# Eight-core retention and convolution layer: order of the first key and query projections, of the first loads, and of the output projection's waits

## Chip, cores and metric

The kernel runs on all 8 cores of one Trainium2 chip, each core with its own batch entries and no exchange between them. The time is the device time in microseconds (us) of the slowest core.

## What is computed

One layer over 2048 prompt tokens and 4 x 64 sample tokens per core (2304 tokens, model width 1024):

```
q, k, v, g, cb, cc, cx, gr, gc = split(x @ w_in)          # 11264 columns
q = rotary(q); k = rotary(k) / 16
o, S = retention(q, k, v, S0)                              # 4 heads, chunks of 64, carried state
r = (silu(g) * rms_norm(o)) @ w_ret_out
c = (cb * conv3(cc * cx)) @ w_conv_out
m = sigmoid(gr) * r + sigmoid(gc) * c
h = layer_norm(ALPHA * x + m @ w_o)
a, b = split(h @ w_up)
y = layer_norm(ALPHA * h + (silu(a) * b) @ w_down)         # outputs: y, S, last two rows of cc * cx
```

## The kernel before

The tokens are taken in three stages (s = 0, 1, 2) of 768; a stage has two token chunks of 384 (ci = 0, 1) and six row blocks of 128 (t = 0 to 5). Everything is written out by hand: the generator `steps()` yields one list of steps, and each of the five engine programs walks the same list and issues its own share of each step, with semaphores between the engines. So the order of `steps()` is the order on every engine. `Plan` walks the list once more and gives each step a PSUM bank (P0 to P7, handed out in the order in which they come free) and each weight block one of 12 places in SBUF.

**The start (stage 0, head 0).** The steps `QK` multiply x, transposed, with the key block ("K") or query block ("Q") of a head: two halves (hf), each 8 matmuls of 384 columns into one bank. After two halves comes `rope`, on VectorE: six elementwise operations (L999 to L1006) that turn the two banks with the cosines and sines in `cst` and free the banks. Before, the order is K and Q of chunk 0, then K and Q of chunk 1. Then come the `V0` steps: the values of head 0 for t = 0 to 5, first the lower half of the contraction (kh = 0, four matmuls into each of six banks), then the upper half (kh = 1) of all six. A `V0` step of kh = 0 needs a bank back from a rope. L761 is the first gate step behind them.

**The loads of the start.** ScalarE's queue loads the first key block in four pieces (`w_first`, fp32, into sb_RA; VectorE casts each, L1083). SyncE's (SP) queue loads chunk 0 of x in four pieces (`x_first`, into sb_mT; ScalarE casts each, L909); behind them the cosines of chunk 0 (L1288, 128 x 2 x 384 fp32), the identity for transposes (into sb_scr, cast to sb_idb at L1085, which stands ahead of the first rope on VectorE), a small table `vec`, a wait for the first query block, then the cosines of chunk 1, the mask and two small tables. GpSimd's (POOL) queue casts while it loads: it waits for piece 1 of `w_first`, writes a constant (L1260), then issues the query block (L1246), chunk 1 of x (L1250), and ten more weight blocks: V (two halves), G (two), K and Q of head 1, and so on, 128 x 2048 each. In the profile POOL's queue is q0 (software_dynamic), SP's is q1 and ScalarE's q10 (hardware_dynamic).

**The output projection.** In step `M` the gates and the two branch outputs are formed for eight blocks of 128 channels (c = 0 to 7); the last of each is `CO`, after which VectorE adds the parts into mT (L1155) and raises `merged`. Step `OUT` (L856) multiplies mT of one row block with w_o: two column halves (nh), each 8 matmuls, i.e. one for each channel block. Before, it waits at its start for channel block 7 of its token chunk. In the list O(3, 0), the first row block of chunk 1, stands directly behind the last `CO`.

```
yield from [gr6, gc6, O(0, 0), O(0, 1), r6, L(0), co6, O(1, 0), gr7, O(1, 1), L(1), gc7, O(2, 0), T(0), O(2, 1), r7, co7, L(2),
            O(3, 0), T(1), O(3, 1), O(4, 0), L(3), O(4, 1), T(2), ("next", s), L(4), O(5, 0), e0[0], O(5, 1), e0[1], e0[2], T(3), L(5),
```

O is an `OUT`, L the layer norm on VectorE (L1073, L1076), T the transpose of its result on TensorE (L863), e0 the first steps of the up projection (L873). After them come the rest of the up projection and the down projection (`DN`, L882).

Of the kernel before, what the change touches and what calls it, by code (L numbers as in the profile page):

```python
# [153 lines left out]
def chunk(t):  # L154
    return 0 if t < NT // 2 else 1
# [16 lines left out]
def steps():  # L172

    yield ("init",)
    for ci in range(2):
        for w in "KQ":
            yield ("QK", 0, 0, w, ci, 0)
            yield ("QK", 0, 0, w, ci, 1)
            yield ("rope", 0, 0, w, ci)
# [326 lines left out]
def build_program(cdec):  # L506
# [43 lines left out]
    with es:  # L550
# [93 lines left out]
        merged = signal("merged")  # L644
# [44 lines left out]
        def loaded(s, key):  # L689
            return w_in[plan.slot[s, key]].ev((s, key))  # L690
# [24 lines left out]
        def tensor_program(pe):  # L715
# [10 lines left out]
            for st in order:  # L726
# [120 lines left out]
                    mm.then_inc(full[plan.bank[st]], 1)  # L847
                elif k == "OUT":
                    _, s, t, nh = st
                    pe.wait_ge(*merged.ev((s, 7, chunk(t))))  # L850
                    ps = bank(st)
                    for kh in range(2):
                        pe.wait_ge(*loaded(s, ("O", nh, kh)))
                        wk = wv(s, ("O", nh, kh), 4)
                        for i in range(4):
                            mm = pe.do.matmul(ps[:, :], mT(4 * kh + i, t * 128, t * 128 + 128), wk(i), start=(kh == 0 and i == 0), stop=(kh == 1 and i == 3))  # L856
                    mm.then_inc(full[plan.bank[st]], 1)
                elif k == "HT":
# [371 lines left out]
        def pool_program(pool):  # L1230
            def load_weights(step):
                for s, key in plan.loads.get(step, []):
                    if (s, key) == (0, ("K", 0)):
                        continue
                    place = plan.slot[s, key]
                    if plan.slot_before[s, key]:
                        g = plan.slot_before[s, key]
                        pool.wait_ge(*made(("V", 0, 0, g[2]) if g[0] == "V0" else g))
                        s0, key0 = plan.before_block[s, key]
                        if s0 == 0 and stored_for_later(key0):  # L1240
                            pool.wait_ge(*w16_out[place].ev(key0))
                    source = w_d
                    if s > 0 and stored_for_later(key):
                        pool.wait_ge(*w16_out[plan.slot[0, key]].ev(key))
                        source = w16_d
                    pool.do.dma_start(out=View(WR, place * 4096, 1, 2048, BF16)(0), in_=source[BLK[key]]).then_inc(*w_in[place].up((s, key)))  # L1246
# [9 lines left out]
            for st in order:  # L1256
                k = st[0]
                if k == "init":
                    pool.wait_ge(*w_first[1].ev(0))
                    pool.do.memset(mhalf(0), -0.5).then_inc(*half_set.up(0))  # L1260
                    pool.wait_ge(*half_set.ev(0))
                    load_weights("second")
                    load_x(0, 1)
                    load_weights("third")
                elif k == "O":
                    _, s, h, t = st
# [19 lines left out]
        def sync_program(sp):  # L1286
# [14 lines left out]
            for st in order:  # L1301
# [5 lines left out]
                if k == "init":  # L1307
                    for i in range(4):
                        sp.do.dma_start(out=xfirst(i), in_=xT_d[:, 2 * CW * i:2 * CW * i + 2 * CW]).then_inc(*x_first[i].up(0))
                    load_cs(0, 0)  # L1310
                    sp.do.dma_start(out=scr(0, 0, 128), in_=ident_d[:, :]).then_inc(*id_in.up(0))
                    sp.do.dma_start(out=vec.flat, in_=vec_d[:, :]).then_inc(*vec_in.up(0))
                    sp.wait_ge(*loaded(0, ("Q", 0)))
                    load_cs(0, 1)
                    sp.do.dma_start(out=maskt((0, 4)).rearrange("p a b -> p (a b)"), in_=mask_d[:, 0:512]).then_inc(*mask_in.up(0))
                    sp.do.dma_start(out=wcs.flat, in_=wc_d[:, :]).then_inc(*wc_in.up(0))
                    sp.do.dma_start(out=haloT.flat, in_=halo_d[:, :]).then_inc(*halo_in.up(0))
# [117 lines left out]
```

## Time and profile before

| what | us |
|---|---|
| runs of the kernel before | 1599.43, 1608.16, 1796.48 (median 1608.16) |
| the profiled execution | 1597.17 |
| its span on the slowest core (core 3) | 1595.9 |
| spans of the eight cores | 1592.4 to 1595.9 |

A span runs from a core's first to its last instruction; the execution's own time adds 1.3 us around it. PE is TensorE (PEld its weight loads), DVE VectorE, ACT ScalarE, POOL GpSimd, SP SyncE; a name such as SPq is the engine's DMA queue. All times in rows are from the start of the span.

### The profile page before, as it was taken

Reading aid. Unit: us, or ns where it says so; the run is one execution under the profiler, and the core shown is the slowest. Engines: PE = TensorE matmul, PEld = TensorE weight load, DVE = VectorE, ACT = ScalarE, POOL = GpSimd, SP = SyncE. Lnnn points to the kernel's source line nnn. Section 1 sums busy time; section 2 is a strip of 40 time slices with the busy share of each in tenths; the row PEclk is TensorE's granted clock in tenths of the full one; section 3 lists DMA queues with packets and bytes.
Section 4 is the critical chain, followed back from the end, with each engine's and each line's share of the span. In section 5 each row is a group of like instructions: output and inputs, shape, how many; then the busy total and the mean of one; then the engine's idle time right before and its main releaser. Section 6 shows DMA issues by size and latency. Waiting matters only on the chain.

```text
span 1595.9 us, 26991 instructions; the slowest of 8 cores (1592.4 to 1595.9 us)
## 1 busy us (share of the span) xinstructions
PE 1565.0 (98%) x9118; PEld 865.7 (54%) x9118; DVE 823.6 (52%) x1528; ACT 429.1 (27%) x857; POOL 253.8 (16%) x468
## 2 busy tenths in 40 slices
PE   5999999999999999999999999999999999999997
PEld 2555566655664455556665566444555566556654
DVE  2566672256222866668324732276666842473226
ACT  1555511112110055552111211005555221121100
POOL 1122211011011222221101210022222110111101
PEclk9999999999999999999999999999999999999999
DMA  9998999999999784337323643257545542235311
GB/s 187 190 187 191 170 238 226 220 241 215 205 221 239 174 271 144 121 116 214 106 67 117 177 146 103 53 132 246 159 133 132 177 135 92 94 118 159 106 41 79
DMA packets 100308, 253.05 MB, mean 159 GB/s; under 512 B 34384, under 2 KB 36048, under 8 KB 100176
## 3 DMA queue, kind: packets, MB, share of 16 engines
q0 software_dynamic: 40752, 149.70, 41.6%
q1 hardware_dynamic: 58848, 100.58, 20.9%
q8 instruction: 78, 1.28, 0.3%
q10 hardware_dynamic: 576, 1.05, 0.2%
q14 instruction: 54, 0.44, 0.1%
HBM read 237.88 MB, written 65.58 MB: 190 GB/s over the span
## 4 chain that ended last, share of the span: by engine, by line
PE 95%; DMA 3%; DVE 1%; issue 1%; POOL 0%; DVEq 0%; ACTq 0%; POOLq 0%; SPq 0%
PE P L873 22%; PE P L761 15%; PE P L822 12%; PE P L845 12%; PE P L882 9%; PE P L834 8%; PE P L740 7%; PE P L856 4%; PE P L813 2%; PE P L795 2%; DMA sb_W<-wb 1%; PE P L785 1%; DMA sb_cst<-cs 1%; DMA sb_RA<-wb 1%; PE P L769 1%
## 5 line engine op out<-in xcount | busy, mean ns | idle before, releaser
L873 PE MATMUL P<-sb_R,sb_W 128*128 128x384 bf16 x2112 | 345.7, 326 | 0.0
L873 PEld LDWEIGHTS P<-sb_R,sb_W 128*128 128x128 bf16 x2112 | 206.3, 98 | 136.0 <-issue 0.6
L761 PE MATMUL P<-sb_W,sb_xT 128*128 128x512 bf16 x1104 | 255.0, 379 | 0.0
L822 PE MATMUL P<-sb_xT,sb_W 128*128 128x384 bf16 x1152 | 196.0, 326 | 0.0
L761 PEld LDWEIGHTS P<-sb_W,sb_xT 128*128 128x128 bf16 x1104 | 106.7, 98 | 125.3 <-issue 2.8
L1246 POOL DMA_DIRECT2D sb_W<-w x174 | 95.7, 551 | 455.2 <-PE P L873 190.3
L740 PE MATMUL P<-sb_xT,sb_W 128*128 128x384 bf16 x768 | 144.3, 334 | 15.4 <-ACT sb_xT L909 14.2
L1151 DVE TENSOR_TENSOR sb_scr<-P,sb_scr 128x384 f32<-128x384 f32 x96 | 53.5, 557 | 197.2 <-PE P L834 165.6
L822 PEld LDWEIGHTS P<-sb_xT,sb_W 128*128 128x128 bf16 x1152 | 111.6, 98 | 74.9 <-issue 0.8
L982 ACT ACTIVATE sb_scr<-P 128x384 f32<-128x384 f32 x132 | 64.8, 491 | 265.1 <-PE P L873 265.0
L845 PE MATMUL P<-sb_xT,sb_W 128*128 128x384 bf16 x768 | 133.1, 326 | 0.0
L834 PE MATMUL P<-sb_RA,sb_W 128*128 128x384 bf16 x768 | 132.6, 326 | 0.0
L974 ACT ACTIVATE sb_scr<-P 128x384 f32<-128x384 f32 x96 | 46.8, 491 | 268.0 <-DVE sb_mT L1155 210.4
L740 PEld LDWEIGHTS P<-sb_xT,sb_W 128*128 128x128 bf16 x768 | 73.6, 99 | 67.1 <-issue 23.5
L1246 POOL DMA_DIRECT2D sb_W<-wb x104 | 57.0, 555 | 323.2 <-DMA w<-sb_W 160.4
L1093 DVE TENSOR_TENSOR sb_sTm<-P,sb_maskt 128x128 bf16<-128x128 f32 x72 | 20.9, 290 | 163.0 <-PE P L777 163.0
L845 PEld LDWEIGHTS P<-sb_xT,sb_W 128*128 128x128 bf16 x768 | 75.2, 98 | 50.3
L834 PEld LDWEIGHTS P<-sb_RA,sb_W 128*128 128x128 bf16 x768 | 75.1, 98 | 50.3
L914 ACT ACTIVATE sb_hset<-P 128x512 bf16<-128x512 f32 x72 | 42.9, 596 | 204.2 <-PE P L761 179.4
L957 ACT ACTIVATE sb_Sbf<-sb_St 128x512 bf16<-128x512 f32 x104 | 63.7, 630 | 76.9 <-DVE sb_St L1116 70.9
L1185 DVE TENSOR_TENSOR sb_mT<-P,sb_scr 128x384 bf16<-128x384 f32 x48 | 26.8, 557 | 98.0 <-PE P L873 98.0
L1116 DVE SCALAR_TENSOR_TENSOR sb_St<-sb_St,P 128x512 f32<-128x512 f32 x120 | 77.0, 683 | 0.2 <-issue 0.2
(102 smaller groups left out, 1765.3 us busy)
## 6 DMA issues: line engine op xcount, KB each, us to landing
sb_W<-w POOLq DMA_DIRECT2D x174, 512.0 KB, 5.2
sb_W<-wb POOLq DMA_DIRECT2D x104, 512.0 KB, 16.5
w<-sb_W SPq DMA_DIRECT2D x87, 512.0 KB, 27.2
sb_xres<-xp SPq DMA_DIRECT2D x16, 512.0 KB, 11.1
sb_xres<-sret SPq DMA_DIRECT2D x16, 512.0 KB, 6.9
ss_o<-sb_xres SPq DMA_DIRECT2D x16, 512.0 KB, 3.8
yp<-sb_RA SPq DMA_DIRECT2D x15, 512.0 KB, 4.9
sb_lnp<-lnp SPq DMA_DIRECT2D x12, 512.0 KB, 7.0
```

The lines of the kernel that those rows point to most:

```text
L740: mm = pe.do.matmul(ps[:, 0:CW], wk(kc, hf * 128, hf * 128 + 128), xT[ci](kc), start=(kc == 0), stop=(kc == 7))
L761: mm = pe.do.matmul(ps[:, :], xT[chunk(t)](4 * kh + i, *xcols(t)), wk(i), start=(kh == 0 and i == 0), stop=(kh == 1 and i == 3))
L822: mm = pe.do.matmul(ps[:, 0:CW], wk(kc, c % 2 * 128, c % 2 * 128 + 128), xT[ci](kc), start=(kc == 0), stop=(kc == 7))
L834: mm = pe.do.matmul(ps[:, 0:CW], wk(i, c % 2 * 128, c % 2 * 128 + 128), goT[ci](8 * kh + i), start=(kh == 0 and i == 0), stop=(kh == 1 and ...
L845: mm = pe.do.matmul(ps[:, 0:CW], wk(kc, c % 2 * 128, c % 2 * 128 + 128), cvT(kc, ci * CW, ci * CW + CW) if name == "CO" else xT[ci](kc), s ...
L856: mm = pe.do.matmul(ps[:, :], mT(4 * kh + i, t * 128, t * 128 + 128), wk(i), start=(kh == 0 and i == 0), stop=(kh == 1 and i == 3))
L873: mm = pe.do.matmul(ps[:, 0:CW], wk(kc, j % 2 * 128, j % 2 * 128 + 128), hT(kc, ci * CW, ci * CW + CW), start=(kc == 0), stop=(kc == 7))
L882: mm = pe.do.matmul(ps[:, :], zT[j](0, t * 128, t * 128 + 128), wv(s, key, 4)(row), start=(i == 0), stop=(i == NJ - 1))
L957: act.do.activation(out=Sbf(a + hf), in_=St(2 * h + hf), func=AF.Copy).then_inc(*state_cast.up((s, h, t + 1)))
L982: act.do.activation(out=into_scratch(st), in_=P[plan.bank[st]][:, 0:CW], func=AF.Silu).then_inc(free[plan.bank[st]], 1)
L1116: dve.do.scalar_tensor_tensor(out=St(a), in0=St(a), scalar=float(cdec[0, h]), in1=P[plan.bank[g]][:, :], op0=ALU.mult, op1=ALU.add).then_i ...
L1246: pool.do.dma_start(out=View(WR, place * 4096, 1, 2048, BF16)(0), in_=source[BLK[key]]).then_inc(*w_in[place].up((s, key)))
```

## The change

Three things are changed. In `steps()` the keys of both token chunks now stand ahead of the queries of both. At the start of POOL's program the constant is written first, then POOL waits for piece 2 of `w_first` (not piece 1) and issues chunk 1 of x ahead of the query block. At the start of SP's program a wait for the last piece of x chunk 0 stands ahead of the cosines; the cosines of chunk 1 follow the identity directly, and the wait for the query block is gone. In `OUT`, each matmul waits for its own channel block.

```diff
@@ -172,8 +172,8 @@
     yield ("init",)
-    for ci in range(2):
-        for w in "KQ":
+    for w in "KQ":
+        for ci in range(2):
             yield ("QK", 0, 0, w, ci, 0)
             yield ("QK", 0, 0, w, ci, 1)
             yield ("rope", 0, 0, w, ci)
@@ -847,12 +847,12 @@
                     _, s, t, nh = st
-                    pe.wait_ge(*merged.ev((s, 7, chunk(t))))
                     ps = bank(st)
                     for kh in range(2):
                         pe.wait_ge(*loaded(s, ("O", nh, kh)))
                         wk = wv(s, ("O", nh, kh), 4)
                         for i in range(4):
+                            pe.wait_ge(*merged.ev((s, 4 * kh + i, chunk(t))))
                             mm = pe.do.matmul(ps[:, :], mT(4 * kh + i, t * 128, t * 128 + 128), wk(i), start=(kh == 0 and i == 0), stop=(kh == 1 and i == 3))
@@ -1256,11 +1256,11 @@
                 if k == "init":
-                    pool.wait_ge(*w_first[1].ev(0))
                     pool.do.memset(mhalf(0), -0.5).then_inc(*half_set.up(0))
                     pool.wait_ge(*half_set.ev(0))
+                    pool.wait_ge(*w_first[2].ev(0))
+                    load_x(0, 1)
                     load_weights("second")
-                    load_x(0, 1)
                     load_weights("third")
@@ -1307,11 +1307,11 @@
                         sp.do.dma_start(out=xfirst(i), in_=xT_d[:, 2 * CW * i:2 * CW * i + 2 * CW]).then_inc(*x_first[i].up(0))
+                    sp.wait_ge(*x_first[3].ev(0))
                     load_cs(0, 0)
                     sp.do.dma_start(out=scr(0, 0, 128), in_=ident_d[:, :]).then_inc(*id_in.up(0))
+                    load_cs(0, 1)
                     sp.do.dma_start(out=vec.flat, in_=vec_d[:, :]).then_inc(*vec_in.up(0))
-                    sp.wait_ge(*loaded(0, ("Q", 0)))
-                    load_cs(0, 1)
```

On TensorE, the first 32 key and query matmuls of the program; landed_w1 is the query block of head 0, landed_xT1 chunk 1 of x, and P2 to P5 are banks:

```order
-L740 MATMUL P2<-sb_xT,sb_W 128x384 [waits landed_w1]
+L740 MATMUL P2<-sb_xT,sb_W 128x384 [waits landed_xT1]
 L740 MATMUL P2<-sb_xT,sb_W 128x384 x7
 L740 MATMUL P3<-sb_xT,sb_W 128x384 x8
-L740 MATMUL P4<-sb_xT,sb_W 128x384 [waits landed_xT1]
+L740 MATMUL P4<-sb_xT,sb_W 128x384 [waits landed_w1]
 L740 MATMUL P4<-sb_xT,sb_W 128x384 x7
 L740 MATMUL P5<-sb_xT,sb_W 128x384 x8
```

Banks P2 and P3 now hold the keys of chunk 1 and P4 and P5 the queries of chunk 0; before it was the other way round.

On SP's queue, at the start of the program; L1288 are the cosines (chunk 0 first, then chunk 1), landed_w1 again the query block, landed_xfirst3 the last piece of x chunk 0:

```order
 L1309 DMA sb_mT<-xT 128x768 x3
+L1288 DMA sb_cst<-cs 128x2x384 [waits landed_xfirst3]
+L1312 DMA sb_scr<-ident 128x128
 L1288 DMA sb_cst<-cs 128x2x384
-L1311 DMA sb_scr<-ident 128x128
-L1312 DMA sb_vec<-vec 128x16
-L1288 DMA sb_cst<-cs 128x2x384 [waits landed_w1]
+L1314 DMA sb_vec<-vec 128x16
 L1315 DMA sb_maskt<-maskT 128x512
```

Both transfers of cosines now stand behind the last piece of x, with only the identity between them.

On TensorE, the output projection of stage 0 at O(3, 0), the first row block of token chunk 1; `merged` is raised by VectorE for each channel block:

```order
 L845 MATMUL P1<-sb_R3,sb_W 128x384 x7
-L856 MATMUL P2<-sb_W,sb_mT 128x512 [waits merged,taken_2]
-L856 MATMUL P2<-sb_W,sb_mT 128x512 x7
+L856 MATMUL P2<-sb_W,sb_mT 128x512 [waits taken_2]
+L856 MATMUL P2<-sb_W,sb_mT 128x512 x5
+L856 MATMUL P2<-sb_W,sb_mT 128x512 [waits merged] x2
 L863 MATMUL P0<-sb_idb,sb_gg 128x128 [waits h_cast,taken_0]
```

The wait for `merged` has moved from the first of the eight matmuls to the last two.

## Rows read from the trace of the kernel before

**Rows 1.** The page: span, and the chain that ended last, by engine.

```profile
span 1595.9 us, 26991 instructions; the slowest of 8 cores (1592.4 to 1595.9 us)
...
PE 95%; DMA 3%; DVE 1%; issue 1%; POOL 0%; DVEq 0%; ACTq 0%; POOLq 0%; SPq 0%
```

**Rows 2.** Waits of TensorE, core 3, whole span: total us, times, longest.

```profile
PE P L740 <- ACT sb_xT L909: 14.2, 4, 9.8
PE P L856 <- DVE sb_mT L1155: 4.8, 3, 1.6
PE P L750 <- DVE sb_scr L1000: 2.4, 1, 2.4
```

**Rows 3.** Timeline, core 3's start: start, us, instruction, count [idle before <-releaser].

```profile
14.28 0.52 DVE L1083 CAST sb_W<-sb_RA 128x512 bf16<-128x512 f32 x1 [2.86 <-DMA sb_RA<-wb]
...
15.65 0.84 ACT L909 ACTIVATE sb_xT<-sb_mT 128x768 bf16<-128x768 f32 x1 [0.73 <-DMA sb_mT<-xT]
...
16.64 3.36 PE L740 MATMUL P<-sb_xT,sb_W 128*128 128x384 bf16 x10 [0.78 <-ACT sb_xT L909]
...
20.74 10.44 PE L740 MATMUL P<-sb_xT,sb_W 128*128 128x384 bf16 x48 [0.74 <-DMA sb_W<-wb]
...
31.02 3.62 PE L750 MATMUL P<-sb_W,sb_xT 128*128 128x512 bf16 x16
...
35.89 0.56 DVE L999 TENSOR_TENSOR sb_scr<-P,sb_cst 128x384 f32<-128x384 f32 x1 [3.85 <-DMA sb_cst<-cs]
...
37.06 7.13 PE L750 MATMUL P<-sb_W,sb_xT 128*128 128x512 bf16 x32 [2.43 <-DVE sb_scr L1000]
...
39.15 0.56 DVE L999 TENSOR_TENSOR sb_scr<-P,sb_cst 128x384 f32<-128x384 f32 x1 [0.17 <-DVE sb_hset L1006]
...
44.03 1.89 PE L761 MATMUL P<-sb_W,sb_xT 128*128 128x512 bf16 x8
```

**Rows 4.** Timeline, core 7's start.

```profile
18.95 0.55 SPq L1288 DMA_DIRECT2D sb_cst<-cs  x1
19.01 2.76 PE L740 MATMUL P<-sb_xT,sb_W 128*128 128x384 bf16 x16 [0.30 <-DMA sb_W<-wb]
...
32.33 0.56 DVE L999 TENSOR_TENSOR sb_scr<-P,sb_cst 128x384 f32<-128x384 f32 x1 [8.11 <-DMA sb_cst<-cs]
...
40.47 1.89 PE L761 MATMUL P<-sb_W,sb_xT 128*128 128x512 bf16 x8
```

**Rows 5.** Spans and granted TensorE clock of cores.

```profile
core 3: 1595.9 us, clock 0.999
...
core 7: 1592.4 us, clock 0.999
```

**Rows 6.** DMA queues: packets, MB, share; core 7, 16 to 22; core 3, 26 to 34.

```profile
q0 software_dynamic: 184, 0.93, 103.6%
...
q0 software_dynamic: 295, 1.07, 79.2%
q1 hardware_dynamic: 296, 0.45, 22.6%
```

**Rows 7.** DMA issues, core 3, from 12.40 and 14.65 us: last number issue to landing.

```profile
sb_xT<-xT POOLq DMA_DIRECT2D x1, 768.0 KB, 13.0
...
sb_W<-wb POOLq DMA_DIRECT2D x1, 512.0 KB, 26.9
```

**Rows 8.** Core 3 by stretches: busy us of each engine, then PEclk, DMA share, GB/s.

```profile
20.00:30.00 10.00, 9.26 (x42) 4.88 (x43) 4.24 (x10) 0.00 (x0) 0.53 (x1) 1.00 1.01 173
```

**Rows 9.** Timeline, core 3, behind the last CO of stage 1.

```profile
880.22 0.56 DVE L1155 TENSOR_TENSOR sb_mT<-sb_scr 128x384 bf16<-128x384 f32 x1
...
881.03 1.89 PE L856 MATMUL P<-sb_W,sb_mT 128*128 128x512 bf16 x8 [1.58 <-DVE sb_mT L1155]
...
901.69 1.28 DVE L1076 SCALAR_TENSOR_TENSOR sb_gg<-sb_RA,sb_stat,sb_lnp 128x1024 bf16<-128x1024 f32 x1 [0.18 <-DVE sb_RA L1073]
...
904.88 0.61 PE L863 MATMUL P<-sb_idb,sb_gg 128*128 128x128 bf16 x8
```

## The prediction

> **What bounds the kernel now.** I read the page first, then TensorE's waits over the whole span, then the start instruction by instruction, then the DMA queues under it. The page shows TensorE on 95% of the chain that ended last [rows 1]. So an edit counts only where TensorE stands still, and the list of its waits is short: 14.2 us for the first pieces of x at the very start, 4.8 us in three waits of the output projection for the merged channels, and 2.4 us of the first value matmuls for a bank that VectorE's rope frees [rows 2]. The first and the last of these lie at the start. The change touches the start and the three waits of the output projection.
>
> At the start of core 3 the reader is to see a race. The last piece of x chunk 0 is cast at 15.65; 16 matmuls of the first keys and 48 of the other keys and queries end at 31.0; 16 value matmuls follow, and then TensorE stands for 2.43 us, since the cosines of chunk 1 land only at 35.9: the rope begins at 35.89, its second operation gives the bank back, and TensorE goes on at 37.06, 1.17 us after the cosines. The other 32 value matmuls take 7 us and the gate step L761 begins at 44.03 [rows 3]. Core 7 gets the same cosines at 32.33 and begins L761 at 40.47, 3.56 us earlier [rows 4]; its span is 3.5 us shorter [rows 5]. So a delay of the start comes out at the end one for one, and the start of L761 is the figure to predict.
>
> **The start, step by step.** The cosines are what decides. On core 7 SP issues the second ones at 18.95; they land at 32.33, 13.4 us later [rows 4]. Two things are in that time. From 16 to 22 queue q0 moves 184 packets and q1 has no row at all: POOL's loads hold the engines, and for 3 us after SP's issue nothing of it moves. Later, on core 3 from 26 to 34, the queues take turns, 295 packets against 296, 37 a microsecond for q1 [rows 6]. The cosines of one chunk are 128 x 2 rows, 256 packets, so 6.9 us of moving and 6.5 us of waiting make the 13.4.
>
> Before, the cosines of chunk 0 and the identity are issued while only x and the first keys are under way, and slip through beside them. The change sends both sets behind the last piece of x. That piece lands on core 3 by 15.65; with nothing of the cosines beside it I take 15.3. By then POOL has issued the large loads: it waits for piece 2 of the first keys, cast at 14.28 [rows 3]. So SP's transfers meet the queue in the state in which core 7's second cosines met it. The first cosines then take 13.4 us and land at 28.7. The identity (128 packets) and the second cosines (256) follow on the same queue, 384 / 37 = 10.4 us: 39.1. Before it was 35.9 (core 7: issued only at 18.95, and in at 32.33), since the other 384 packets had gone ahead.
>
> The Trainium skill ("DMA: Bandwidth & Descriptors", Queues, rings and completion order) says that each DMA engine goes round between the queues that have work, a packet at a time; the 295 against 296 of this trace agree. By that rule alone, with turns from the first packet on, the 640 packets would be through at 15.3 + 17.3 = 32.6, and the sum would be -2.0 us. The 3 us after core 7's issue in which q1 moves nothing do not agree with it, and the measured 13.4 us decides.
>
> Then the new order of steps. Banks P2 and P3 now hold keys of chunk 1, so the third and fourth value groups, not the fifth and sixth, wait for the second cosines; P4 and P5 come back one rope later. A rope takes 3.26 us (35.89 to 39.15 [rows 3]). With the cosines at T: third group at T + 1.17; the fifth at T + 3.26 + 1.17 = T + 4.43; the sixth 0.93 later, as a bank's two operations take, ends at T + 6.23; 24 matmuls of the upper half at 0.216 us (7 us for 32 [rows 3]) are 5.2 us. L761 begins at T + 11.4. Before, 24 + 8 matmuls were left behind the bank and it began at T + 8.1. With T = 39.1: 50.5.
>
> The clock. Core 3's ten matmuls from 16.64 lie 0.32 us apart, 384 columns at 1.2 GHz; the 48 from 20.74 end at 0.163, which is 2.4 GHz [rows 3], while the granted clock is written as 1.00 all through [rows 8]. On core 7 the 16 from 19.01 take 2.76 us, the upper level at once [rows 4]. The gap of 2.43 us cost no level: the 32 behind it run at 0.216. Now TensorE stands for some 5 us ahead of the third group, which no row shows. Bounds: nothing, or all 32 matmuls from the fifth group on at the lower level, 32 x 0.216 = 6.9 us. Core 7 needed 10 such matmuls and some before, core 3 about 26; of 512 columns that is 8 to 19 of these, 1.7 to 4.2 us. I take 2.5. L761 begins at 53.0 against 44.03: +9.0 us.
>
> What lies beside it. Chunk 1 of x goes ahead of the query block: the pair was in by 12.4 + 13.0 = 25.4 [rows 7]. POOL issues x up to 1.9 us later (14.3 against 12.4), so the pair is in by 25.4 to 27.3, and keys and queries end at 31 to 33. The wait for the second cosines hides this; without that cover it costs 0 to 1.9 us. The gate weights (second half issued at 14.65, landed 26.9 later at 41.6 [rows 7]) and the head-1 weights behind them come up to 3 us later, as the small packets now share their time, and TensorE some 9 us later: no wait. What is queued behind SP's new wait is only cosines, identity, vec, mask and two small tables; of these the mask is used first behind L761. VectorE casts the identity before its first rope, at about 32, ahead of T. Swapping keys and queries in itself costs TensorE nothing, the count being the same.
>
> **The output projection.** Of the eight matmuls of O(3, 0) seven need no channel block 7 and can run in the gap of 1.58 us: 7 x 0.216 = 1.51 us [rows 9]. The eighth starts where the first started, at 881.03. That is 1.5 us in each stage, 4.5 us in all; bounds are 0, if the wait comes back at once, and 4.7. What would be late next is VectorE's chain to the last transpose: L1076 ends at 902.97 and L863 begins at 904.88 [rows 9], 1.9 us of slack against 1.5. So I keep the 4.5. The added waits are met when they are reached: of the 32 value matmuls some wait for banks and weights too, and they still lie 0.216 apart [rows 3]. I cost them at nothing (bound: below 0.01 us each, some 24 in the three stages, 0.3 us).
>
> **Sum.** +9.0 - 4.5 = +4.5 us: span 1595.9 becomes 1600.4, the execution of 1597.17 becomes 1601.7. The runs shown are 1599.43 and, as the median, 1608.16, that is 2.3 and 11.0 above the profiled one. I take the lower: 1599.43 + 4.5 = 1603.9, rounded 1604.
>
> **Rivals.**
> - *SP's packets get in sooner* (B). For it: POOL's first packets may be only just starting at 15.3. The Trainium skill ("DMA: Bandwidth & Descriptors", the table at its head) gives about 0.6 us to the first byte for SP's path; by it the sum would be near no change, but core 7's empty q1 speaks against it. From rows: 2 us of waiting in place of 6.5 gives T = 34.6, L761 at 48.5, +4.5 - 4.5 = 0: 1599.4. This is the point of decision: T below 34.6 makes the start pay for itself.
> - *The cosines are not late at all* (C), the other side. Four pieces of x and of keys, 2.6 MB, came in 14.6 us from 1.06 [rows 3]; at that rate 0.85 MB take 4.9 us and T is near 20. Then no value group waits: keys and queries to 31, 48 value matmuls of 0.216 to 41.4, 2.6 us better; but the gate weights of 41.6 come 1 to 3 us later, which leaves about 1. With the 4.5: -5.5, 1593.9. For it: q1 was served well before q0 began. Against: POOL now issues before SP.
> - *The queue wait is paid again* for the identity and the second cosines, or the clock stays low through all values (D): T + 9 at most, 1613.
>
> **How the numbers follow.** Forecast 0.52, B 0.18, C 0.22, D 0.08. The range takes in C's time, D's, and the spread between the runs shown: 1594 to 1615. A measurement of this kernel tells about 2% from no change, which is 32 us; all four cases lie inside it. Faster by over 2%: 0.01; slower by over 2%: 0.02, for a serialisation that I do not see; within 2%: 0.97.
>
> **What would show it.** In the profile after, on the slowest core: q1 empty for some 4 us behind SP's first issue at about 15; first cosines near 29, identity near 32, second cosines near 39; TensorE waiting at the third value group (L750) for VectorE's L1000 for 5 us or more, and again at the fifth; matmuls 0.43 us apart behind it; L761 at about 53. In the output projection three waits of 1.58 us gone or under 0.2, and O(3, 0) begun 1.5 us ahead of L1155's end. The forecast is wrong if the second cosines land before 34.6, if the values run without a wait, if L863 picks up the saved time, or if TensorE waits for weights behind L761.

## The result, and the profile after

The kernel after took 1607.04 to 1611.06 us (median 1609.93), the kernel before 1596.51, 1599.43 and 1608.16 (median 1599.43). Some executions of every kernel here run at a lower granted clock on one die or both and are up to some 320 us longer; this list, and all medians and ratios below, leave them out. The ratio is 1.0058, 95% interval 1.003 to 1.0085, so slower by 9.3 us where 4.5 were forecast. Its profiled execution took 1610.58, against 1597.17.

The page of after, core 7 (the chain that ended last), and the spans and granted TensorE clocks of the cores:

```profile
span 1609.3 us, 27014 instructions; the slowest of 8 cores (1596.5 to 1609.3 us)
...
PE 92%; DMA 4%; DVE 1%; SPq 1%; issue 1%; POOL 0%; DVEq 0%; POOLq 0%
```

```profile
core 0: 1598.9 us, clock 0.995
...
core 3: 1604.4 us, clock 0.995
...
core 5: 1599.9 us, clock 0.997
core 6: 1605.8 us, clock 0.992
core 7: 1609.3 us, clock 0.993
```

Before, all cores lay within 3.5 us [rows 5]; now they lie 13 us apart. SP's queue and the DMA have come into the chain, where 95% was TensorE's [rows 1]. TensorE's waits, core 7 (total us, times, longest):

```profile
PE P L740 <- ACT sb_xT L909: 13.5, 3, 10.5
PE P L750 <- DVE sb_scr L1000: 5.8, 2, 4.8
PE P L740 <- DMA sb_xT<-xT: 4.9, 1, 4.9
PE P L813 <- DVE sb_lnp L1131: 4.7, 1, 4.7
PE P L761 <- issue: 3.3, 1, 3.3
```

Against [rows 2] (core 3 there, core 7 here): L856 is gone from the list, the wait for the bank at L750 has grown from 2.4 to 5.8, there is a new one for x chunk 1, and a new one at L813, in the update of the state. That last one the forecast does not have. The start of core 7, to be held against [rows 3, 4]:

```profile
14.82 0.67 SPq L1288 DMA_DIRECT2D sb_cst<-cs  x1
...
24.12 10.69 PE L740 MATMUL P<-sb_xT,sb_W 128*128 128x384 bf16 x48 [4.94 <-DMA sb_xT<-xT]
...
34.18 0.23 DVE L1085 CAST sb_idb<-sb_scr 128x128 bf16<-128x128 f32 x1 [18.73 <-DMA sb_scr<-ident]
...
35.82 1.95 PE L750 MATMUL P<-sb_W,sb_xT 128*128 128x512 bf16 x8 [1.01 <-DVE sb_scr L1000]
...
41.36 0.56 DVE L999 TENSOR_TENSOR sb_scr<-P,sb_cst 128x384 f32<-128x384 f32 x1 [3.63 <-DMA sb_cst<-cs]
...
42.53 10.87 PE L750 MATMUL P<-sb_W,sb_xT 128*128 128x512 bf16 x40 [4.76 <-DVE sb_scr L1000]
...
53.23 1.03 PE L761 MATMUL P<-sb_W,sb_xT 128*128 128x512 bf16 x4
```

SP issues at 14.8, the second cosines let the rope begin at 41.36, TensorE stands 4.76 us ahead of the third value group, and the gate step L761 begins at 53.23. On the eight cores it begins at 49.4 to 53.5; before it was at 40.5 to 44.0.

From here one figure serves for all that follows: the **tail**, a core's span less the start of L761. Before it is 1551.9 on core 3 (1595.9 - 44.03), and 1551.9 to 1553.1 on all eight. After it is 1547.2, 1547.1 and 1546.4 on cores 0, 1 and 5, and 1551.7 to 1556.1 on cores 3, 4, 6 and 7, the four that wait at L813 (core 2: 1550.2, with 1.8 us at L769 that have no releaser). I take 1546.6 as the tail without any wait; the cores without one have 1546.4 to 1547.2. So the slowest cores compare as +9.2 at the start (53.23 against 44.03), -5.3 from the output projection on (1551.9 to 1546.6), and +9.5 behind L761 on core 7 (1556.1 - 1546.6): together the +13.4 from 1595.9 to 1609.3.

**Where the 9.5 lie.** Core 7 from 87 us, the rows that lead to the wait:

```profile
87.78 9.62 SPq L1330 DMA_TRANSPOSE sb_RA<-sb_lnp  x1
97.49 4.56 SPq L1306 DMA_DIRECT2D w<-sb_W  x2
...
107.27 11.06 SPq L1330 DMA_TRANSPOSE sb_RA<-sb_lnp  x1
...
109.70 0.81 PE L761 MATMUL P<-sb_W,sb_xT 128*128 128x512 bf16 x3 [3.28 <-issue]
...
118.42 1.09 SPq L1306 DMA_DIRECT2D w<-sb_W  x2
...
120.94 0.20 ACT L943 ACTIVATION_READ_ACCUMULATOR sb_junk<-P 128x1 f32 x1
...
130.09 0.62 POOL L1246 DMA_DIRECT2D sb_W<-wb  x1 [15.60 <-DMA w<-sb_W]
130.76 0.27 POOL L1270 TENSOR_SCALAR sb_stat<-sb_stat,sb_vec 128x1 f32<-128x1 f32 x1
131.18 0.56 POOL L1273 TENSOR_TENSOR sb_stat<-sb_stat,sb_ucar 128x1 f32<-128x1 f32 x1
...
131.85 0.75 DVE L1131 SCALAR_TENSOR_TENSOR sb_lnp<-P,sb_stat,sb_gg 128x512 bf16<-128x512 f32 x1 [8.05 <-POOL sb_stat L1273]
...
132.75 0.58 PE L813 MATMUL P<-sb_hset,sb_kp 128*128 128x512 bf16 x1 [4.71 <-DVE sb_lnp L1131]
```

Read from below. TensorE waits for a bank that VectorE gives back in L1131; L1131 waits for the statistic of its head, L1270 and L1273, two operations of one column on POOL; these stand behind POOL's next weight load L1246; and that may not overwrite its place before the bf16 copy of the old weights (w<-sb_W, L1306) has left it. ScalarE had the input of the statistic ready at 121.14, and at its other places L1270 follows within 0.4 us; here it begins at 130.76. The statistic comes some 9 us late, since POOL works in order.

Which copy is it? SP issues copies at 97.49 and at 118.42. The issue and the time to landing of the first copy of each pair:

```profile
w<-sb_W SPq DMA_DIRECT2D x1, 512.0 KB, 32.1
...
w<-sb_W SPq DMA_DIRECT2D x1, 512.0 KB, 13.6
```

The first landed at 97.49 + 32.1 = 129.6, half a microsecond ahead of POOL's load; the other only at 132.1, behind it. So POOL waited for the copy of 97.49. It was issued behind a transposing DMA whose issue took 9.62 us (87.78), and then it was 32.1 us under way. The transposing DMA of 107.27, whose issue takes 11 us, stands behind it in the queue.

The same wait is in the trace of before, core 7, and I had not looked for it:

```profile
104.90 0.62 POOL L1246 DMA_DIRECT2D sb_W<-wb  x1 [6.62 <-DMA w<-sb_W]
...
w<-sb_W SPq DMA_DIRECT2D x1, 512.0 KB, 8.9
```

There it is 5.5 to 7.4 us long on seven cores, and neither VectorE nor TensorE notices. The copy landed 8.9 us after its issue, though the transposing DMA ahead of it had been just as slow (11.92 us to issue). After, it is under 6 us on cores 0, 1, 2 and 5, where TensorE does not wait at L813 (0.2 us at most), and 14.1 to 16.8 on the others, where it waits 3.2 to 5.9. TensorE waits for what exceeds some 11 us (15.60 - 4.71 = 10.9; core 6: 16.84 - 5.94 = 10.9). That slack belongs to this place alone: over the whole span core 7 has 30 waits of POOL for copies (before: 33), up to 23.4 us long near 285 us (before: 24.2), and TensorE feels none of the others.

The rest of core 7's 9.5 us: 3.28 at L761 with no releaser in the record, and behind the wait at L813 a lower granted clock, 0.87 in the ten microseconds from 133 (the field ahead of the DMA share), which is some 1.3 us:

```profile
128.00:133.00 5.00, 0.29 (x2) 0.21 (x2) 1.15 (x3) 0.00 (x0) 2.66 (x6) 0.91 0.73 240
133.00:143.00 10.00, 10.00 (x45) 4.38 (x44) 5.27 (x11) 4.71 (x9) 2.44 (x6) 0.87 1.02 147
143.00:153.00 10.00, 10.00 (x66) 5.70 (x65) 6.56 (x13) 5.27 (x12) 1.87 (x5) 1.00 1.04 155
```

### The profile page after: what moved, and what is told of

It reads as the page before. It is cut to its first block, busy times and chain, and to the rows that moved or that the text cites. A ratio compares the mean times of both kernels' runs of the same rounds, so it can differ in the third digit from the quotient of the medians.

```text
span 1609.3 us, 27014 instructions; the slowest of 8 cores (1596.5 to 1609.3 us)
## 1 busy us (share of the span) xinstructions
PE 1568.8 (97%) x9118; PEld 866.5 (54%) x9118; DVE 822.9 (51%) x1528; ACT 429.9 (27%) x857; POOL 253.8 (16%) x468
## 4 chain that ended last, share of the span: by engine, by line
PE 92%; DMA 4%; DVE 1%; SPq 1%; issue 1%; POOL 0%; DVEq 0%; POOLq 0%
PE P L873 21%; PE P L761 14%; PE P L822 12%; PE P L845 12%; PE P L882 9%; PE P L834 8%; PE P L740 6%; PE P L856 4%; DMA w<-sb_W 2%; PE P L813 2%; PE P L795 1%; DMA sb_cst<-cs 1%; PE P L785 1%; DMA sb_mT<-xT 1%; PE P L750 1%
## 5 line engine op out<-in xcount | busy, mean ns | idle before, releaser
L761 PE MATMUL P<-sb_W,sb_xT 128*128 128x512 bf16 x1104 | 256.3, 380 | 3.3 <-issue 3.3
L822 PE MATMUL P<-sb_xT,sb_W 128*128 128x384 bf16 x1152 | 196.0, 326 | 0.0
L761 PEld LDWEIGHTS P<-sb_W,sb_xT 128*128 128x128 bf16 x1104 | 107.0, 98 | 129.6 <-issue 8.2
L1246 POOL DMA_DIRECT2D sb_W<-w x174 | 95.6, 551 | 453.0 <-PE P L873 188.1
L740 PE MATMUL P<-sb_xT,sb_W 128*128 128x384 bf16 x768 | 144.5, 334 | 18.4 <-ACT sb_xT L909 13.5
L822 PEld LDWEIGHTS P<-sb_xT,sb_W 128*128 128x128 bf16 x1152 | 111.5, 98 | 75.0 <-issue 0.8
L834 PE MATMUL P<-sb_RA,sb_W 128*128 128x384 bf16 x768 | 132.6, 326 | 0.0
L740 PEld LDWEIGHTS P<-sb_xT,sb_W 128*128 128x128 bf16 x768 | 73.8, 100 | 69.9 <-issue 26.1
L1246 POOL DMA_DIRECT2D sb_W<-wb x104 | 56.8, 553 | 334.2 <-DMA w<-sb_W 162.9
L834 PEld LDWEIGHTS P<-sb_RA,sb_W 128*128 128x128 bf16 x768 | 75.1, 98 | 50.3
```

The source lines that it names most:

```text
L740: mm = pe.do.matmul(ps[:, 0:CW], wk(kc, hf * 128, hf * 128 + 128), xT[ci](kc), start=(kc == 0), stop=(kc == 7))
L761: mm = pe.do.matmul(ps[:, :], xT[chunk(t)](4 * kh + i, *xcols(t)), wk(i), start=(kh == 0 and i == 0), stop=(kh == 1 and i == 3))
L822: mm = pe.do.matmul(ps[:, 0:CW], wk(kc, c % 2 * 128, c % 2 * 128 + 128), xT[ci](kc), start=(kc == 0), stop=(kc == 7))
L834: mm = pe.do.matmul(ps[:, 0:CW], wk(i, c % 2 * 128, c % 2 * 128 + 128), goT[ci](8 * kh + i), start=(kh == 0 and i == 0), stop=(kh == 1 and ...
```

## The experiments

Each kernel was timed against the kernel before. e1 to e4 share one set of its runs (median 1597.5), e5 to e8 another (1598.6), e9 to e11 a third (1598.0, two executions) and e12 and e13 a fourth (1607.5, four executions). The sets differ, so variants are compared within a set, and between sets by L761 and the tails of the profiled executions.

### The change taken apart: e1 to e4

**e1**: the kernel before with only the waits of the output projection moved.

```diff
-                    pe.wait_ge(*merged.ev((s, 7, chunk(t))))
...
                         for i in range(4):
+                            pe.wait_ge(*merged.ev((s, 4 * kh + i, chunk(t))))
```

> The kernel before with the output projection's waits of the change alone. Theory: the three waits of 1.58 us vanish, the start is untouched and no wait appears behind it, so every core's span is 4.75 us shorter, ratio 0.997. Rival (the saved time comes back at the last transpose L863): ratio 1.000 and a wait of L863 for L1076.

Measured: 1594.5, ratio 0.9978 (0.9955 to 1.0001). The three waits of L856 are gone; L761 begins at 41.0 to 43.8, on most cores a little later than before; the tail is 1546.4 to 1547.8 on cores 1, 2, 4, 6 and 7. Core 5 waits 1.2 us at L813, where POOL waited 12.1: the second wait can come with the old start too.

**e2**: the kernel after with the old wait of the output projection, so the new start alone.

> The changed kernel with the output projection's wait as before, so only the start is changed. Theory: L761 begins at 49 to 54 us as in the changed kernel, and some cores wait 3 to 6 us at L813 near 125 us for VectorE's gating, which waits for GpSimd behind a weight store; ratio 1.0085 to 1.009. Rival (the L813 wait comes with the new waits of the output projection or by chance of one run): no core waits at L813, ratio about 1.006.

Measured: 1611.4, ratio 1.0066 (1.0038 to 1.0095). L761 at 51.2 to 55.2; the three waits of L856 are back, and with them the tail of before, 1551.4 to 1554.1. Only core 2 waits at L813 (1.7 us, where POOL waited 12.57): less than the theory's 3 to 6 us on some cores, and more than the rival's none. This run leaves open whether the wait hangs on the output projection's waits; e4, which has the old ones and waits 3.2 and 7.8 us, shows that it does not.

**e3**: the kernel after without SP's wait for the last piece of x.

```diff
-                    sp.wait_ge(*x_first[3].ev(0))
                     load_cs(0, 0)
```

> The changed kernel without SP's wait for the last piece of x, so both sets of cosines and the identity go out at once behind x. Theory (the late cosines are the whole loss at the start): second cosines in by about 20 us, values without a wait for a bank, L761 at 40 to 43.5 us; with the output projection's 4.75 us the ratio is 0.995 to 0.998, and no wait at L813, as that one hangs on TensorE being late. Rival (the order of x and queries costs as well): L761 at 45 us or later though the cosines are in. Rival for the second wait (it has another cause than the late start): L813 waits 3 us or more on some core here too.

Measured: 1603.6, ratio 1.0026 (1.0009 to 1.0044). L761 comes back to 42.8 to 45.2: nearly the whole delay of the start is SP's wait. It is 1 to 3 us later than in the kernel before, since TensorE now waits 3.2 to 5.3 us for chunk 1 of x. But the gain does not come home. Cores 1, 2 and 4 have spans of 1590.8 to 1592.1; the other five wait at L813. Core 5:

```profile
...
PE P L813 <- DVE sb_lnp L1131: 7.1, 1, 7.1
PE P L740 <- DMA sb_xT<-xT: 3.2, 1, 3.2
```

So the wait at L813 is no echo of a late start: here TensorE is early and it is longer; the theory for this run, that it hangs on TensorE being late, is refuted. SP's queue, the copy's time to landing and POOL's load on the same core:

```profile
84.22 10.80 SPq L1329 DMA_TRANSPOSE sb_RA<-sb_lnp  x1
95.12 4.27 SPq L1306 DMA_DIRECT2D w<-sb_W  x2
99.49 14.42 SPq L1329 DMA_TRANSPOSE sb_RA<-sb_lnp  x1
...
w<-sb_W SPq DMA_DIRECT2D x1, 512.0 KB, 23.5
```

```profile
119.17 0.62 POOL L1246 DMA_DIRECT2D sb_W<-wb  x1 [18.02 <-DMA w<-sb_W]
```

POOL stands from 101.15 on; the copy left at 95.12 and landed 23.5 us later, at 118.6.

**e4**: the kernel before with only SP's new start.

```diff
+                    sp.wait_ge(*x_first[3].ev(0))
                     load_cs(0, 0)
                     sp.do.dma_start(out=scr(0, 0, 128), in_=ident_d[:, :]).then_inc(*id_in.up(0))
+                    load_cs(0, 1)
                     sp.do.dma_start(out=vec.flat, in_=vec_d[:, :]).then_inc(*vec_in.up(0))
-                    sp.wait_ge(*loaded(0, ("Q", 0)))
-                    load_cs(0, 1)
```

> The kernel before with only SP's new start (wait for the last piece of x, then cosines, identity, cosines), the steps and GpSimd's loads as before. Theory: second cosines land at 37 to 41 us as in the changed kernel, but only the fifth and sixth value group wait for them, so L761 begins 8.1 to 9 us behind them, at 46 to 49.5 us, 3 us earlier than in the changed kernel; ratio 1.004 to 1.007 (the output projection's waits are as before). Rival (the order of keys and queries costs nothing of itself): L761 at 49 to 54 us.

Measured: 1610.1, ratio 1.0064 (1.0042 to 1.0087). With the cosines as late as after, but the old order of steps, L761 begins at 46.7 to 50.0. On core 6 the second cosines are there at 38.51 and L761 begins at 46.65, 8.1 behind; after, core 7, it is 11.9 behind (41.36 to 53.23). The order K, K, Q, Q thus costs over 3 us by itself once the cosines are late, as it puts the wait two value groups earlier. Cores 0 and 5 wait at L813, 3.2 and 7.8 us, and cores 1 and 7 stand 2.6 and 4.8 us at L761 with no releaser.

### The second wait: e5 and e6

**e5**: the kernel after without the bf16 copies (L1306, and POOL's two waits for them); stages 1 and 2 read their weights in fp32 again. It leaves out the stores to w16_d, and so it takes away POOL's wait, the copies' place in SP's queue and their traffic all at once.

```diff
-                        s0, key0 = plan.before_block[s, key]
-                        if s0 == 0 and stored_for_later(key0):
-                            pool.wait_ge(*w16_out[place].ev(key0))
...
-                for key in plan.first_used.get(st, []):
-                    place = plan.slot[0, key]
-                    sp.wait_ge(*loaded(0, key))
-                    sp.do.dma_start(out=w16_d[BLK[key]], in_=View(WR, place * 4096, 1, 2048, BF16)(0)).then_inc(*w16_out[place].up(key))
```

> The changed kernel without the bf16 copies of the weights: nothing is stored, GpSimd waits for no store, and stages 1 and 2 load the fp32 weights again. Theory (the second loss is GpSimd's in-order wait for a store that sits behind SP's transposes, and its statistics behind that wait): no core waits at L813, and the spans are L761's start plus 1547.2, that is 1597 to 1601; ratio 1.000 to 1.003. If stages 1 and 2 then wait for their larger loads, new TensorE waits for sb_W show it. Rival (the memory traffic itself holds TensorE): waits of 3 us or more near 125 us remain.

Measured: 1600.6, ratio 1.0002 (0.9972 to 1.0032), ten of eleven executions within 2.2 us of each other. L761 begins at 49.1 to 54.8; no core waits at L813, and the tail is 1546.4 to 1546.7 on all eight. TensorE's waits on core 5, where all four belong to the start:

```profile
PE P L740 <- DVE sb_W L1083: 10.2, 1, 10.2
PE P L750 <- DVE sb_scr L1000: 7.9, 2, 4.7
PE P L740 <- DMA sb_xT<-xT: 2.2, 1, 2.2
PE P L740 <- ACT sb_xT L909: 1.6, 2, 0.9
```

The spread of the kernel after behind L761 is gone with the copies.

**e6**: the kernel after with the same four lines in ScalarE's program instead of SP's.

> The changed kernel with the stores of the weights issued by ScalarE in place of SP, so that they no longer stand behind the transposes. Theory (the store is late because of its place in SP's queue): GpSimd's wait for a store near 125 us falls below 8 us and no core waits at L813, ratio 1.001 to 1.004. Rival 1 (the DMA engines are slow in that stretch, whoever issues): GpSimd still waits 10 us or more on some cores. Rival 2: ScalarE is held at its own issues and TensorE waits for ScalarE instead, ratio above 1.006.

Measured: 1659.4, ratio 1.0337 (1.0291 to 1.0382), so the second rival. ScalarE is held at its issues: TensorE waits up to 14.3 us for VectorE at L813 or L822 on seven cores, and 6 to 19 us at L761 with no releaser. POOL's wait near 125 us shrinks to 4.7 to 5.7 us on seven cores, but not because the copy is early: it lands 27 to 33 us after its issue, at 121.3 to 127.5, as late as on the waiting cores of the kernel after. POOL only gets there later, as TensorE has been held. So being out of SP's queue, behind no transposing DMA, did not make the copy land sooner.

### Mending the start: e7 and e8

**e7**: e3 with POOL waiting for the second piece of the first keys (w_first[1]), not the third.

> The kernel with both sets of cosines at once behind x (as the run before it without SP's wait), and with GpSimd waiting for piece 1 of the first keys, as the kernel before does, but with x still ahead of the query block. Theory (the 4 to 5 us that TensorE waits for chunk 1 of x come from GpSimd's later issue, 2 us of them): x arrives 1.5 to 2.5 us earlier, L761 at 41 to 43 us in place of 42.8 to 45.2. Rival (the loads' rate sets it, x being larger than the query block): L761 moves by less than 1 us.

Measured: 1604.8, ratio 1.0014 (0.9992 to 1.0037). POOL issues x at 9.5 to 11.4 in place of e3's 12.5 to 14.6, but it lands at 22.9 to 25.5 (e3: 23.1 to 24.4), TensorE waits for it as long (2.5 to 5.9 us) and L761 begins at 42.7 to 45.8. Here the x of chunk 1 is bound by what the DMA moves, not by when it is issued. Seven cores wait at L813, 2.7 to 8.8 us, and core 2 stands 5.9 us at L761 with no releaser.

**e8**: the kernel before with e1's waits and with the second cosines sent right behind the identity.

```diff
                     sp.do.dma_start(out=scr(0, 0, 128), in_=ident_d[:, :]).then_inc(*id_in.up(0))
+                    load_cs(0, 1)
                     sp.do.dma_start(out=vec.flat, in_=vec_d[:, :]).then_inc(*vec_in.up(0))
-                    sp.wait_ge(*loaded(0, ("Q", 0)))
-                    load_cs(0, 1)
```

> The kernel before with the output projection's new waits, and the cosines of chunk 1 issued directly behind the identity without a wait; keys and queries and GpSimd's loads as before. Theory: second cosines in by 20 us, no value group waits for a bank, L761 at 40.3 to 41.7 us on all cores, spans 1587.5 to 1590 but for cores that wait at L813; ratio 0.995 to 0.998 and not slower than the run with the output projection alone (0.9978). Rival (early cosines only push x and the query block back): L761 not earlier than 42 us.

Measured: 1604.2, ratio 1.0015 (0.9989 to 1.0040). L761 begins at 41.4 to 45.9, not earlier than before; the loads give back what the cosines gain (chunk 1 of x lands at 25.7 to 28.7, before at 23.8 to 25.6). Six cores wait at L813, 3.1 to 8.6 us.

### Without the copies, on other starts: e9 to e11

**e9**, **e10** and **e11** are e1, e3 and e8 with e5's edit. They leave out the copies too.

> The kernel before with the output projection's waits per row block, and without the bf16 stores of the first chunk's weights: the second chunk loads them in fp32 again. Left out: the copies to w16_d and the second chunk's reading of them. Theory (a core's span is the start of its third value group plus a constant tail, about 1546.5 us when neither the output projection nor the scores wait): third value groups at 41 to 44, no wait at L813 on any core, none at L856, slowest span near 1590.5, run near 1592, 0.4 to 0.6% under the kernel before. Rival (the tail of 1546.5 belongs to the kernel after alone): spans over 1595 or a new wait of TensorE over 2 us.

> The kernel after without SP's wait for the last piece of x ahead of the cosines, and without the bf16 stores. Its twin with stores had third value groups at 42.8 to 45.2 and scores waiting on five cores, 3.2 to 7.6 us. Theory (the second loss is POOL's wait for the stored weight and nothing else): third value groups again at 42.8 to 45.3, no wait at L813, spans these plus 1546.5, so at most 1592, run near 1593: about 0.7% under the twin with stores. Rival (part of that loss is something else that early cosines cause): spans of 1595 and over on the cores that waited before.

> The kernel before with the output projection's waits per row block, the second chunk's cosines right behind the identity without a wait, and without the bf16 stores. Its twin with stores ran at 1604 with scores waiting on six cores, 3.1 to 8.6 us. Theory: third value groups at 41.4 to 46, no wait at L813, slowest span near 1592, run near 1593.5, level with the variant that leaves the cosines behind SP's wait. Rival (early cosines cost something beside POOL's wait): over 3 us slower than that variant.

Measured: 1592.9 (four executions), 1594.8 and 1594.3 (three each); ratios 0.997 (0.9926 to 1.0014), 0.9991 (0.9926 to 1.0055) and 0.9982 (0.9935 to 1.0029). The times are too wide to rank the three; the traces tell more.

| | L761 begins | tail, cores with no wait behind L761 | wait at L813 |
|---|---|---|---|
| before | 40.5 to 44.0 | none: 1551.9 to 1553.1 with L856's 4.8 | none |
| e1 | 41.0 to 43.8 | 1546.4 to 1547.8 | core 5, 1.2 |
| e9 | 40.8 to 42.7 | 1546.4 to 1547.0 | none |
| e3 | 42.8 to 45.2 | 1547.2 to 1547.4 | 5 cores, 3.2 to 7.6 |
| e10 | 42.5 to 45.2 | 1547.1 to 1547.3 | none |
| e8 | 41.4 to 45.9 | none | 6 cores, 3.1 to 8.6 |
| e11 | 41.4 to 46.0 | 1547.1 to 1547.4 | none |
| after | 49.4 to 53.5 | 1546.4 to 1547.2 | 4 cores, 3.2 to 5.9 |
| e5 | 49.1 to 54.8 | 1546.4 to 1546.7 | none |

The theory holds on 21 of 24 cores to within 0.9 us of the tail it gives, 1546.5. The expected run times were 1592, 1593 and 1593.5; the medians came 0.8 to 1.8 us higher, with single executions up to 8 us above. In the profiled executions single cores have another wait: e9's core 4 stands 5.0 us at L822 with no releaser, and its core 0 2.0; e10's core 4 stands 6.9 us at L834 for a transposing DMA (sb_RA<-sb_lnp). So slow transposing DMAs can reach TensorE without the copies too; what the two waits at L822 are stays open.

### What makes the copy late: e12 and e13

**e12** is the kernel after with the copies issued by POOL, **e13** is e3 with the same; the computation is whole. POOL's loads then share their queue with the copies, but no transpose stands ahead of them.

```diff
+                for key in plan.first_used.get(st, []):
+                    place = plan.slot[0, key]
+                    pool.wait_ge(*loaded(0, key))
+                    pool.do.dma_start(out=w16_d[BLK[key]], in_=View(WR, place * 4096, 1, 2048, BF16)(0)).then_inc(*w16_out[place].up(key))
```

> The kernel after, with the bf16 stores issued by POOL (behind its statistics of the same step) instead of SP; the computation is whole. Theory (a store is late because it stands in SP's queue behind transposes whose issue takes 10 to 15 us): POOL never waits over 8 us for a store, no wait at L813, spans = third value group + 1546.5 as without stores, slowest 1599 to 1602. Rival 1 (a store is late wherever it is issued, since the DMA engines are full around 100 us): waits of POOL for the store of 12 us and more, and L813 waits 3 to 8 us on some cores. Rival 2 (POOL's own wait for the load that it is to store takes the place): L813 waits on DVE L1131 with POOL idle before the new line.

> The same for the kernel after without SP's wait for the last piece of x, the variant whose scores waited 3.2 to 7.6 us on five cores with SP's stores. Theory: third value groups at 42.8 to 45.3, POOL's waits for a store under 8 us, no wait at L813, spans up to 1592, run near 1593.5. Rival 1: L813 waits on several cores and a run near 1603, as with SP's stores. Rival 2: as for the run before.

Measured: e12 1636.7, ratio 1.0182 (1.0142 to 1.0222); e13 1627.3, ratio 1.0122 (1.0083 to 1.0161). Up to 160 us, POOL's longest wait for a copy in e12 is 4.8 to 6.6 us on every core, and none waits at L813. In e13 it is 8.8 to 12.7, near 74 us and for an earlier copy, and TensorE waits 1.2 to 2.9 us at L813 near 78 us on four cores, which the theory did not expect; at the place where e3 waited up to 18.5, POOL now waits 3.7 to 8.5 and TensorE not at all. The transposing DMAs are quick to issue in both kernels, 4.0 us at most in the whole run. Core 5 of e12 (ns at least, median, at most):

```profile
L1330 SPq DMA_TRANSPOSE sb_RA<-sb_lnp x48: 1174/1182/2370, 65.1 to 1271.7; - x48
```

So the transposing DMAs are slow where the copies share SP's queue, as well as the other way round. What the second wait takes shows when the copy it hangs on is followed through all kernels (us; the first column is the issue of SP's last transposing DMA ahead of it):

| cores | transposing DMA | copy issued at | to landing | POOL waits | TensorE at L813 |
|---|---|---|---|---|---|
| before, all | 10.8 to 13.0 | 93.7 to 97.2 | 8.6 to 10.9 | 5.5 to 7.4 | none |
| after, 0, 1, 2, 5 | 1.2 to 5.3 | 85.2 to 91.6 | 21.1 to 23.1 | 0 to 5.4 | none |
| after, 3, 4, 6, 7 | 9.4 to 11.3 | 93.8 to 99.1 | 25.4 to 32.1 | 14.1 to 16.8 | 3.2 to 5.9 |
| e3, 1, 2, 4 | 8.7 to 10.7 | 93.5 to 96.3 | 9.3 to 16.3 | 2.6 to 10.4 | none |
| e3, 0, 3, 5, 6, 7 | 10.3 to 11.7 | 93.1 to 95.3 | 21.0 to 25.9 | 14.1 to 18.5 | 3.2 to 7.6 |
| e12, all | 1.2 to 2.9 | 91.4 to 95.9 | 15.4 to 20.1 | 0.2 to 4.9 | none |
| e13, all | 1.2 to 1.5 | 87.2 to 89.4 | 18.9 to 22.9 | 3.7 to 8.5 | none |

Either alone was harmless: a copy that leaves some 10 us late behind a slow transposing DMA and lands in 9 to 16 us (before; three cores of e3), or one that takes over 20 us but leaves early (four cores of after; e13). TensorE waits where both come together. e12 and e13 take the first away, and e12 shortens the landing against after's waiting cores; why landing takes 9 us in one kernel and over 20 in another is not shown.

The slowest span expected of e12, 1599 to 1602, was missed by 34 us (1636.0), and the run expected of e13, near 1593.5, by as much. With copies and loads in one queue TensorE waits for weights near 500 to 565 us on every core of e12, 5.5 to 14.1 us at L882 and 6.0 to 8.9 at L740, a loss that neither theory nor rival had.

## Why the prediction went as it did

The mechanism forecast for the start happened, nearly step by step; the time behind L761 did not.

- **A delay of the start comes out at the end one for one**: right. The tail is the same to 0.3 us on the eight cores of e5, whose L761 begins anywhere from 49.1 to 54.8.
- **The cosines behind POOL's loads**: right as a mechanism, too short by 2.3 us on core 7 (second cosines at 41.36, forecast 39.1; identity cast at 34.18, forecast about 32); on the eight cores they came at 36.9 to 41.4. The first 6 us on core 7 are as read from core 7 of before [rows 6]: little of q1 moves beside q0. On cores 1, 2, 5 and 6 q1 moved 102 to 201 packets there, so the 13.4 us of one core was no fixed price. Then the queues take turns. Packets of after, core 7, in 16 to 22, 22 to 26 and 34 to 41 us (q0, q1):

```profile
q0 software_dynamic: 135, 0.79, 84.5%
q1 hardware_dynamic: 31, 0.05, 3.5%
```

```profile
q0 software_dynamic: 127, 0.48, 74.0%
q1 hardware_dynamic: 125, 0.19, 23.3%
```

```profile
q0 software_dynamic: 288, 1.04, 87.8%
q1 hardware_dynamic: 287, 0.33, 19.3%
```

  From 22 us on the counts agree with the rule of turns per packet (the Trainium skill, "DMA: Bandwidth & Descriptors", Queues, rings and completion order); ahead of that they do not. By that rule alone T was 32.6. The forecast of q1 wholly empty for 4 us was too strict: it moved a few packets.
- **L761 11.4 us behind the second cosines, by the new order**: right (11.87 measured on core 7 and 11.4 to 12.4 on the eight, with the clock in it; e4 with the old order 8.1).
- **The clock, 2.5 us**: mis-sized. TensorE stood 4.76 us and the granted clock did fall, to 0.50 in the four microseconds from 42, but was back at 0.90 in the next four:

```profile
42.00:46.00 4.00, 3.47 (x9) 1.23 (x10) 3.72 (x8) 0.00 (x0) 0.00 (x0) 0.50 1.01 205
46.00:50.00 4.00, 4.00 (x19) 1.67 (x18) 3.62 (x9) 0.60 (x1) 0.00 (x0) 0.90 0.96 166
```

  Since TensorE has other bank waits there to hide in, it cost 11.87 - 11.4 = 0.5 us (0 to 1.0 on the eight cores). This error of 2.0 and that of 2.3 in T cancel, which is why L761 at 53.2 against 53.0 looks better than the working was. Also not foreseen: the wait of 4.94 us for x chunk 1, and the fall of the granted clock behind it, to 0.54 from 26 to 30 us. The late cosines covered both, as argued for that cover.
- **The output projection, -4.5 us**: right in kind, low by about 0.8: the tail goes from 1551.9 to 1546.6, and e1 shows that alone. The seven free matmuls fill the gap and L863 does not take it up. The three waits are 4.8 of the 5.3, already over the bound of 4.7; the rest is a wait for a weight load at L740 near 525 us, 0.45 us on core 3 before (up to 1.4 on others), which core 7 of after does not have. The working had no such term.
- **The step that failed**: "The gate weights [...] and the head-1 weights behind them come up to 3 us later, as the small packets now share their time, and TensorE some 9 us later: no wait." This put everything behind L761 at nothing; the runs showed +9.5 us there on the slowest core. I asked only whether weights would be late for TensorE. POOL also has the statistics in its queue, and its loads wait for the copies in SP's. I read TensorE's waits alone, and so the 5.5 to 7.4 us that POOL already waited before, with some 11 us until TensorE feels it, were not in the working. e5 shows that what the tail gained goes with the copies: +5.1 to +9.5 us on the four cores that wait, none in e5, and the ratio falls from 1.0058 to 1.0002. Since the slowest core counts, the run pays for the worst of eight. In the profiled executions the start and the output projection make +3.9 (9.2 - 5.3), close to the 4.5 forecast, and the second wait with what goes with it makes +13.4 of that; 3.3 of its 9.5 us are the stand at L761 with no releaser, which is not explained. The ratio of the runs gives less, +9.3, as before's include one of 1608.16.
- **Rivals**: B and C had the cosines at 34.6 or 20, and they came at 36.9 to 41.4. D's price, a second wait of the start, was not paid; its time came near by another road.

Two things stay open. One is what decides, with the same program, whether a transposing DMA takes 1.2 us to issue (core 1 of after, at 83.9) or 9.6 (core 7, at 87.8), and whether the copy then lands in 9 us or in over 20. The other: the kernel before has, in the two large sets, executions at 1596 to 1598 and others up to 1610, and in the latter one to three cores stand 6 to 15 us above the rest (in the one of 1609.46, core 5 at 1608.2 and the others at 1592.1 to 1595.1). That they are executions with this second wait would fit, but none of them was traced. Of the whole computations e1 is the best: 1594.5, 0.2% under the kernel before, at the edge of what was measured.

## What to carry to other kernels

Read the waits of the engines that are off the critical path too: a wait that costs nothing has a length and a slack, and a change that shifts transfers spends the slack. Where one engine does small operations that others need and also waits, in order, for transfers, follow that wait back through every queue it depends on, here from a weight's place through a copy to the transposes ahead of it. Make sure of the very transfer it hangs on by its landing time: the copy issued last before a wait ends need not be the one waited for. And split the span at a landmark that every variant has: start against tail told more here than any of the medians, which differ by less than their own spread.

## What the runs showed of the hardware

- The issue of a transposing DMA by SP took 1.2 us at most places and 9 to 16 us at some, and nothing behind it in SP's queue was issued meanwhile. With the copies in SP's queue the slow ones lay between 69 and 166 us (before, 69 and 83 us on core 7: 11.3 and 11.9). With the copies in POOL's queue (e12, e13) none took over 4.0 us in the whole run. Without copies (e5, e9 to e11) none took over 2.5 us up to 600 us, and then some took up to 19.6.
- A copy of 512 KB landed in 8.6 to 10.9 us before and in 21.1 to 32.1 after, at the same place of the program; 27 to 33 from ScalarE's queue (e6), 15.4 to 20.1 from POOL's (e12).
- In such a jam the DMA engines are busy and move little. After, core 7 and then core 1, 90 to 100 us; the last two fields are DMA share and GB/s. The four cores that later wait at L813 moved 32 to 57 GB/s in this stretch, the other four 129 to 234:

```profile
90.00:100.00 10.00, 10.00 (x60) 5.18 (x59) 3.69 (x9) 4.41 (x11) 2.78 (x6) 1.00 1.62 33
```

```profile
90.00:100.00 10.00, 10.00 (x65) 5.61 (x64) 6.64 (x14) 5.10 (x11) 1.97 (x4) 1.00 1.08 187
```

- TensorE stood 1.8 to 5.9 us at L761, L769 or L822 with no releaser in the record, in after, e4, e7, e8 and e9, and up to 11.5 us in e6. Not explained.
- With the same copies the kernel after was 3.4% slower than the kernel before when ScalarE issued them (e6), 1.8% when POOL did (e12) and 0.6% when SP did.
